# New order tables and PSUM banks for a two-layer streaming encoder on eight cores

**Profile.** One profiled execution on the slowest core, in us unless ns is written; L12 is line 12 of the kernel. 1 busy time (PEld: TensorE's weight loads), 2 busy tenths in 40 slices (PEclk: granted clock), 3 DMA queues, 4 the chain that ended last, 5 costly groups with the idle time before them and its releaser, 6 DMA issues.

```text
span 716.3 us, 20879 instructions; the slowest of 8 cores (711.5 to 716.3 us)
## 1 busy us (share of the span) xinstructions
PE 656.2 (92%) x8363; PEld 484.1 (68%) x8363; DVE 539.3 (75%) x1260; ACT 479.8 (67%) x946; POOL 336.7 (47%) x396
## 2 busy tenths in 40 slices
...
GB/s 186 204 165 116 32 89 56 135 157 80 138 183 65 3 148 96 55 99 89 166 158 227 188 200 163 98 171 96 119 150 119 112 140 67 175 101 118 94 32 86
...
## 3 DMA queue, kind: packets, MB, share of 16 engines
...
q0 software_dynamic: 4432, 16.79, 14.0%
...
## 4 chain that ended last, share of the span: by engine, by line
PE 69%; DVE 16%; ACT 5%; issue 5%; POOL 3%; DMA 1%; SPq 0%; DVEq 0%; ACTq 0%; POOLq 0%
PE psb L665 20%; PE psb L660 13%; PE psb L1025 8%; PE psb L687 7%; DVE t_EA L1409 4%; PE psb L1090 2%; PE psb L889 2%; PE psb L746 1%; PE psb L894 1%; PE psb L822 1%; DVE t_EA L1406 1%; PE psb L1068 1%; PE psb L874 1%; PE psb L761 1%; PE psb L1034 1%
## 5 line engine op out<-in xcount | busy, mean ns | idle before, releaser
L1409 DVE SCALAR_TENSOR_TENSOR t_EA<-psb,t_par,t_EA 128x256 f32<-128x256 f32 x288 | 119.5, 475 | 8.5 <-ACT t_EA L1161 7.9
L687 PE MATMUL psb<-t_EA,t_Wab 128*128 128x259 bf16 x768 | 105.4, 287 | 9.6 <-DMA t_Wab<-wab 4.3
L687 PEld LDWEIGHTS psb<-t_EA,t_Wab 128*128 128x128 bf16 x768 | 74.9, 103 | 28.2 <-DMA t_Wab<-wab 4.5
L1762 POOL TENSOR_TENSOR t_thp<-t_thp,t_EA 128x512 f32<-128x512 f32 (+1 forms) x54 | 63.9, 1183 | 50.5 <-ACT t_thp L1168 47.1
L665 PE MATMUL psb<-t_Wab,t_EA 128*128 128x512 bf16 (+2 forms) x392 | 78.8, 346 | 3.7 <-DVE t_EA L1409 1.3
L660 PE MATMUL psb<-t_xb,t_Wab 128*128 128x128 bf16 (+1 forms) x1088 | 64.7, 218 | 0.8 <-DVE t_DT L1672 0.8
L665 PE MATMUL psb<-t_Wab,t_xb 128*128 128x512 bf16 (+1 forms) x272 | 64.0, 379 | 0.0
L660 PE MATMUL psb<-t_EA,t_Wab 128*128 128x128 bf16 x1024 | 63.1, 219 | 0.3 <-ACT t_EA L1209 0.3
L1783 POOL TENSOR_SCALAR t_rst<-t_st 128x1 f32<-128x1 f32 (+1 forms) x17 | 3.8, 221 | 125.4 <-ACT t_EA L1329 67.1
L660 PEld LDWEIGHTS psb<-t_xb,t_Wab 128*128 128x128 bf16 x1088 | 60.1, 98 | 2.3 <-DVE t_DT L1672 1.3
L660 PEld LDWEIGHTS psb<-t_EA,t_Wab 128*128 128x128 bf16 x1024 | 59.2, 97 | 1.9 <-ACT t_EA L1209 0.8
...
## 6 DMA issues: line engine op xcount, KB each, us to landing
...
t_Wab<-wab POOLq DMA_DIRECT2D x5, 1024.0 KB, 12.1
...
```

The lines of the kernel that those rows point to most:

```text
L687: i = on.at(e.matmul(bank[b][:, 0:259], lhsT=WC(c)[:, j, k, :], rhs=XT[u % 2][:, k, :], start=(k == 0), stop=(k == 7)))
L1409: on.at(e.scalar_tensor_tensor(out=yv[k % 4], in0=bank[bk][:, r:r + 256], scalar=w, in1=yv[k % 4], op0=ALU.mult, op1=ALU.add)).then_inc(dv ...
L1762: on.at(e.tensor_tensor(out=pair_of(thp[:], W), in0=pair_of(thp[:], W), in1=pair_of(yv2(k), W), op=ALU.mult)).then_inc(pool_silu)
```

**Old kernel.**

| what | value |
|---|---|
| median of 3 runs | 718.62 us (717.99 to 813.59) |
| the profiled execution | 717.88 us, span of its slowest core 716.3 us |
| spans of the eight cores | 711.5 to 716.3 us, granted clock 0.978 to 0.983 |
| TensorE (PE) busy | 656.2 us, 92% |
| VectorE (DVE) busy | 539.3 us, 75% |
| ScalarE (ACT) busy | 479.8 us, 67% |
| GpSimd (POOL) busy | 336.7 us, 47% |
| chain that ended last | PE 69%, DVE 16%, ACT 5%, issue 5%, POOL 3% |

**Reference program.**

```python
def ab_layer(h, ...):
    z = rms_norm(h, norm_g) @ w_in
    a_q, a_k, a_v, a_g, b_qkv, b_g, b_beta, b_alpha = split_cols(z, AB_WIDTHS)
    # mixer A: chunk-banded attention with sinks, gated
    q = rms_norm(a_q.reshape(Bn, T, A_HEADS, A_HEAD_DIM), q_norm)
    k = rms_norm(a_k.reshape(Bn, T, A_KV_HEADS, A_HEAD_DIM), k_norm)
    o_a = swa_prompt(q, k, v, sinks)            # or swa_sample, with the cache
    o_a = o_a.reshape(Bn, T, A_WIDTH) * jax.nn.silu(a_g)
    # mixer B: causal conv of 4 taps, SiLU, L2 norm, gated delta rule in triangular blocks
    c, new_hist = causal_conv(b_qkv, conv_hist, conv_w)
    o_b, s_new = gated_delta_rule(bq, bk, bv, beta, g, s0.astype(f32), chunk)
    o_b = rms_norm(o_b, o_norm).astype(h.dtype).reshape(Bn, T, B_WIDTH) * jax.nn.silu(b_g)
    y = h + jnp.concatenate([o_a, o_b], axis=-1) @ w_out

def pool_layer(h, ...):
    z = rms_norm(h, norm_g) @ w_in
    u, gate = z[..., :C_WIDTH], z[..., C_WIDTH:]
    # trailing means over 2/4/8/16 positions minus the token, one map per group of channels
    mixed = jnp.einsum('btgc,gcd->btgd', pooled.reshape(Bn, T, POOL_GROUPS, C_GROUP), w_grp)
    y = h + (mixed * scale * jax.nn.silu(gate)) @ w_out
```

**Modification.** The five order tables and the banks in TensorE's table are replaced; nothing else is. The search that had made the tables in use was carried on from them with another seed. Each table holds the same steps as before (802, 691, 675, 231 and 191 for TensorE, ScalarE, VectorE, GpSimd and SyncE). In TensorE's table 553 steps stand at another place, most by a few places, and 599 have another bank. Below are the heads of the tables, and the end of TensorE's.

```diff
--- before.py
+++ after.py
@@ -47,168 +47,168 @@
...
 ORDER_PE = """
-NB.0:7 NB.1:1 NB.2:5 PC.1.0.0:7 PC.1.0.1:6 PC.1.0.2:1 PC.1.0.3:4 PC.0.0.0:6 PC.1.1.0:3 PC.1.1.1:0 PC.1.1.2:1 PC.1.1.3:4 PC.0.1.0:7
-PC.1.2.0:6 PC.1.2.1:5 PC.1.2.2:4 PC.1.2.3:1 PC.0.2.0:3 PQ.0:2 DT.0.0:3 PK.0:7 PQ.1:6 PK.1:3 PQ.2:0 PK.2:1 AT.0:5 MX:2 MY:2 AS.0.0.0:6
-NB.3:3 NB.4:2 AS.0.0.1:5 AS.0.0.2:6 AS.0.0.3:3 AS.0.0.4:4 AS.0.1.0:0 AS.0.1.1:7 AV.0.0:4 DY2.0:5 AS.0.1.2:3 AS.0.1.3:2 DV.0:1 DG.0.0:0
...
-EP.16.0:5 EG.16.1:0 EM.16.0:1 EP.16.1:6 EO.15.0:7 EO.15.1:3 EM.16.1:4 EO.16.0:0 EO.16.1:7
+NB.0:4 NB.1:7 NB.2:4 PC.1.0.0:5 PC.1.0.1:0 PC.1.0.2:1 PC.1.0.3:6 PC.0.0.0:2 PC.1.1.0:3 PC.1.1.1:1 PC.1.1.2:6 PC.1.1.3:0 PC.0.1.0:5
+PC.1.2.0:1 PC.1.2.1:2 PC.1.2.2:4 PC.1.2.3:0 PQ.0:7 PC.0.2.0:5 PK.0:6 PQ.1:5 DT.0.0:0 PQ.2:1 AT.0:7 MX:0 PK.1:3 PK.2:2 MY:4 AS.0.0.0:4
+AS.0.0.1:6 NB.3:3 NB.4:0 AS.0.0.2:5 AS.0.0.3:3 AS.0.0.4:6 AS.0.1.0:4 AS.0.1.1:7 AV.0.0:5 DY2.0:0 AS.0.1.2:2 DV.0:1 AS.0.1.3:3 AS.0.1.4:4
...
+EG.16.0:2 EP.16.0:3 EG.16.1:0 EP.16.1:6 EO.15.0:7 EM.16.0:0 EO.15.1:4 EM.16.1:2 EO.16.0:3 EO.16.1:0
 """
 ORDER_ACT = """
-NA.0 NB.0 NA.1 NA.2 NB.1 NB.2 CA.1.0.0 CA.1.0.1 CA.1.0.2 CA.1.0.3 CB.1.0.0 PC.0.0.0 CA.0.0.0 CB.1.0.1 CA.0.0.1 CB.0.0.0 CA.0.0.2 CA.0.0.3
...
+NA.0 NA.1 NB.0 NA.2 NB.1 NB.2 CA.1.0.0 CA.1.0.1 CB.1.0.0 CA.1.0.2 CA.1.0.3 PC.0.0.0 CB.1.0.1 CA.0.0.0 CA.0.0.1 CA.0.0.2 CB.0.0.0 CA.0.0.3
...
 ORDER_DVE = """
...
 ORDER_POOL = """
-LD.7 LD.13 LD.0 LD.1 NA.0 NA.1 LD.2 LD.3 NA.2 LD.4 HO.0.0 CB.1.0.0 CB.1.0.1 LD.5 CB.0.0.0 LD.6 HO.0.1 CB.0.0.1 CB.1.1.0 CB.1.1.1 CB.0.1.0
...
+LD.7 LD.2 LD.0 NA.0 LD.13 NA.1 LD.1 LD.3 NA.2 LD.4 HA.2 CB.1.0.0 HO.0.0 LD.5 CB.1.0.1 LD.6 CB.0.0.0 CB.0.0.1 CB.1.1.0 HO.0.1 CB.1.1.1
...
 ORDER_SP = """
-LI.1 LI.3 LI.0 LI.9 LI.2 LI.4 LI.10 LI.7 LI.11 LI.8 NA.1 NA.2 LI.6 LI.12 LI.5 NA.3 NA.5 NA.4 SW.2 MX SW.3 CB.2.0.3 CB.2.1.3 SW.4 SW.5 AC.0
-HO.0.2 NA.6 SK.0 SK.1 RI.2.1 CB.2.2.3 AC.1 RI.2.0 SK.2 RI.2.2 AC.2 CI.1 SK.3 NA.7 CB.3.0.3 CB.3.1.3 NA.8 GI.1 NA.9 GI.0 PK.0 CB.3.2.3
...
+LI.9 LI.1 LI.0 LI.3 LI.2 LI.10 LI.4 NA.1 LI.11 LI.7 LI.6 NA.2 LI.5 LI.8 LI.12 NA.3 NA.5 NA.4 AC.0 MX CI.0 PK.0 SW.2 SW.3 CB.2.0.3 SW.4
...
```

More of the change, by code:

```diff
@@ L54 @@
[L54 to L61, removed]
@@ new lines @@
+LX.0.8:22 PK.4:1 DT.1.1:4 DW.0.0:2 AV.1.1:6 PC.2.1.2:7 AS.2.0.1:3 PC.2.1.3:5 AV.2.0:6 G.2.0:3 G.1.1:4 SW.0:76 PC.2.2.0:5 AS.2.1.0:1 SW.1:
+DY2.1:0 PC.2.2.1:1 AT.3:3 AS.2.1.1:0 SW.2: DG.1.0:0 DV.1:2 NB.5:5 SW.3: DG.1.1:1 AS.3.0.0:4 DK.1.0:03 G.2.1:6 AS.3.0.1:0 DK.1.1:12 SK.0:0
+PC.2.2.2:7 AT.4:4 AV.2.1:6 PC.2.2.3:2 AS.3.1.0:5 AS.3.1.1:3 NB.6:0 L1.1:1 PQ.5:6 PK.5:1 SK.1:5 AV.3.0:7 AC.1:4 LR.1.2:5 PQ.6:3 SK.2:5
+LX.1.2:24 LR.1.4:7 PC.3.0.0:0 LX.1.4:27 AS.4.0.0:5 SK.3:6 AC.2:2 LR.1.8:4 PC.3.0.1:1 PC.3.0.2:7 SO:5 LX.1.8:62 PC.3.0.3:4 LR.1.16:6
@@ new lines @@
+PC.3.1.0:1 LX.1.16:60 PC.3.1.1:2 LR.1.32:6 G.3.0:0 LX.1.32:56 PK.6:4 AV.3.1:7 LC1.1:5 PC.3.1.2:6 PC.3.1.3:1 AS.4.0.1:0 G.4.0:7 LC2.1:0
+DT.2.0:5 AV.4.0:0 AC.3:6 DW.1.0:3 DW.1.1:2 PC.3.2.0:1 PC.3.2.1:4 DT.2.1:5 SA.1.0:27 AS.4.1.0:0 G.3.1:3 SB.1.0:60 AS.4.1.1:7 G.4.1:2
+PC.3.2.2:1 AV.4.1:3 DY2.2:0 AT.5:7 PC.3.2.3:6 NB.7:5 NB.8:3 DG.2.0:4 AS.5.0.0:5 DG.2.1:0 AS.5.0.1:3 AS.5.1.0:5 PC.4.0.0:7 AS.5.1.1:4
+PC.4.0.1:0 DK.2.0:53 SA.1.1:21 DK.2.1:62 SB.1.1:45 AT.6:3 AV.5.0:2 PQ.7:6 L1.2:2 AS.6.0.0:3 AS.6.0.1:1 DV.2:5 LR.2.2:4 PK.7:2 G.5.0:3
@@ new lines @@
+LX.2.2:70 AV.5.1:4 AS.6.1.0:5 AC.4:1 AS.6.1.1:7 PC.4.0.2:0 LR.2.4:5 PC.4.0.3:1 PC.4.1.0:7 LX.2.4:54 AT.7:6 PC.4.1.1:3 G.6.0:2 LR.2.8:1
+PC.4.1.2:0 PC.4.1.3:5 PQ.8:4 AS.7.0.0:7 PC.4.2.0:6 LX.2.8:13 PK.8:2 LR.2.16:7 PC.4.2.1:3 LX.2.16:15 PC.4.2.2:7 LR.2.32:1 G.5.1:5
+LX.2.32:03 AV.6.0:6 PC.4.2.3:1 OC.0.0:0 LC1.2:2 NB.9:4 G.6.1:0 AS.7.0.1:6 NB.10:2 LC2.2:3 AV.6.1:7 AC.5:4 DT.3.0:1 DW.2.0:3 DW.2.1:5
+G.7.0:6 OC.1.0:4 PC.5.0.0:2 SA.2.0:10 PC.5.0.1:7 PC.5.0.2:5 DT.3.1:6 PC.5.0.3:4 PQ.9:0 PC.5.1.0:6 PK.9:2 AS.7.1.0:5 PC.5.1.1:7 SB.2.0:31
@@ new lines @@
+G.8.0:4 PC.5.1.2:5 AS.7.1.1:1 AC.6:3 AT.8:7 O.0.0:1 DY2.3:2 PC.5.1.3:0 AV.7.0:3 DG.3.0:6 DG.3.1:1 PQ.10:2 G.7.1:3 DK.3.0:56 DK.3.1:04
+AS.8.0.0:7 DV.3:5 AV.7.1:1 AS.8.0.1:6 SA.2.1:06 L1.3:1 AS.8.1.0:7 AT.9:4 AS.8.1.1:0 AV.8.0:7 LR.3.2:1 PC.5.2.0:0 SB.2.1:73 LX.3.2:54
+AS.9.0.0:1 PC.5.2.1:6 LR.3.4:4 AS.9.0.1:5 G.8.1:7 AS.9.1.0:5 LX.3.4:43 NB.11:0 AC.7:1 AV.8.1:6 LR.3.8:5 PC.5.2.2:1 PC.5.2.3:4 LX.3.8:50
+NB.12:3 LR.3.16:5 PK.10:7 AS.9.1.1:6 LX.3.16:05 G.9.0:3 LR.3.32:5 PC.6.0.0:0 PC.6.0.1:4 AC.8:2 LX.3.32:16 PC.6.0.2:7 LC1.3:2 PC.6.0.3:1
@@ new lines @@
+PQ.11:6 LC2.3:3 AV.9.0:2 DT.4.0:0 DT.4.1:5 AV.9.1:4 DW.3.0:7 DW.3.1:1 PC.6.1.0:3 PC.6.1.1:0 AT.10:2 G.10.0:7 G.9.1:4 PC.6.1.2:3 PK.11:5
+PC.6.1.3:0 G.10.1:7 AS.10.0.0:2 AS.10.0.1:1 AS.10.1.0:0 PC.6.2.0:3 NB.13:6 DY2.4:2 AV.10.0:4 PC.6.2.1:0 AS.10.1.1:1 NB.14:5 AT.11:6
+PC.6.2.2:2 AC.9:1 DG.4.0:7 AV.10.1:5 PQ.12:1 PC.6.2.3:4 DG.4.1:6 PK.12:0 G.11.0:5 AS.11.0.0:7 PC.7.0.0:3 PC.7.0.1:6 AS.11.0.1:4
+AS.11.1.0:5 PQ.13:2 AC.10:4 AS.11.1.1:5 DK.4.0:73 AT.12:0 PK.13:5 DK.4.1:67 AV.11.0:1 PC.7.0.2:3 AS.12.0.0:0 AS.12.0.1:4 AS.12.1.0:7
@@ new lines @@
+L1.4:6 PC.7.0.3:1 LR.4.2:4 PQ.14:6 AV.11.1:7 O.0.1:0 AS.12.1.1:1 LX.4.2:32 PC.7.1.0:4 LR.4.4:0 PC.7.1.1:5 PK.14:7 LX.4.4:10 PC.7.1.2:3
+AC.11:2 LR.4.8:1 DV.4:4 PC.7.1.3:5 PC.7.2.0:2 LX.4.8:14 G.12.0:0 AV.12.0:1 PC.7.2.1:3 PC.7.2.2:4 G.11.1:1 PC.7.2.3:2 AT.13:3 G.12.1:5
+NB.15:0 NB.16:3 AS.13.0.0:4 AS.13.0.1:2 LR.4.16:0 AS.13.1.0:4 AS.13.1.1:2 PC.8.0.0:3 PC.8.0.1:4 AV.12.1:7 O.1.0:1 PC.8.0.2:0 AV.13.0:5
+PC.8.0.3:2 LX.4.16:34 PQ.15:7 OC.1.1:5 PK.15:4 O.1.1:3 OC.2.0:1 LR.4.32:6 AT.14:2 PQ.16:0 SA.3.0:15 AV.13.1:6 PC.8.1.0:2 PC.8.1.1:4
@@ new lines @@
+AS.16.1.1:5 DG.5.1:7 DK.5.0:04 O.4.1:6 DK.5.1:52 O.5.0:7 E2.0:4 O.5.1:2 L1.5:3 EU.0.0:4 AV.16.0:5 DV.5:6 LR.5.2:1 EG.0.0:0 LX.5.2:13
+SA.4.1:74 E2.1:1 EG.0.1:3 LR.5.4:2 EU.0.1:4 LX.5.4:67 SB.4.1:52 EU.1.0:1 LR.5.8:7 EP.0.0:4 EP.0.1:0 OC.3.1:1 E2.2:2 LX.5.8:54 O.6.0:6
+LR.5.16:3 EM.0.0:2 EM.0.1:7 LX.5.16:15 EG.1.0:4 LR.5.32:2 EU.1.1:5 LX.5.32:21 EO.0.0:7 LC1.5:0 EO.0.1:1 LC2.5:7 EU.2.0:0 DW.5.0:5 DW.5.1:2
+DT.6.0:3 SA.5.0:75 DT.6.1:4 O.6.1:6 EP.1.0:2 EG.1.1:3 SB.5.0:74 AC.15:1 EG.2.0:6 OC.4.0:7 EU.2.1:4 DY2.6:1 EG.2.1:0 DG.6.0:7 EP.1.1:3
@@ new lines @@
+OC.5.1:2 SA.6.0:05 DW.6.1:7 O.9.0:6 DT.7.1:4 EU.5.1:3 O.9.1:6 EM.4.1:0 SB.6.0:27 E2.6:5 EG.5.1:4 DY2.7:1 O.10.0:7 DG.7.0:2 EU.6.0:5
+EG.6.0:0 DG.7.1:7 EP.5.0:1 DK.7.0:35 DK.7.1:46 EO.4.0:1 O.10.1:3 EM.5.0:5 L1.7:4 EO.4.1:2 EP.5.1:4 LR.7.2:0 EG.6.1:6 EM.5.1:1 LX.7.2:73
+SA.6.1:52 EU.6.1:7 SB.6.1:23 EP.6.0:5 DV.7:0 LR.7.4:2 EO.5.0:1 OC.6.0:2 EP.6.1:6 LX.7.4:35 O.11.0:7 LR.7.8:3 O.11.1:4 LX.7.8:52 E2.7:0
+EO.5.1:3 LR.7.16:2 EU.7.0:7 LX.7.16:10 EU.7.1:2 LR.7.32:5 EG.7.0:3 EM.6.0:4 LX.7.32:06 EM.6.1:2 EP.7.0:0 LC1.7:4 EG.7.1:1 OC.6.1:6
@@ new lines @@
+EO.6.0:2 O.12.0:7 LC2.7:4 DT.8.0:0 E2.8:2 DW.7.0:7 DW.7.1:3 EP.7.1:6 DT.8.1:5 EO.6.1:7 EM.7.0:4 EU.8.0:1 SA.7.0:36 EU.8.1:7 EM.7.1:1
+O.12.1:0 EP.8.0:3 SB.7.0:76 EO.7.0:1 EO.7.1:3 DY2.8:4 EG.8.0:6 E2.9:7 EP.8.1:3 DG.8.0:4 EG.8.1:2 DG.8.1:4 DK.8.0:56 EU.9.0:0 EM.8.0:5
+EM.8.1:1 DK.8.1:34 EG.9.0:6 SA.7.1:72 EO.8.0:3 EO.8.1:4 L1.8:2 EG.9.1:5 E2.10:3 LR.8.2:7 EU.9.1:2 LX.8.2:64 SB.7.1:37 EP.9.0:1 EU.10.0:2
+EP.9.1:3 DV.8:4 EG.10.0:1 LR.8.4:4 EG.10.1:7 OC.7.0:2 LX.8.4:56 EU.10.1:0 EP.10.0:5 LR.8.8:3 EM.9.0:7 EM.9.1:2 LX.8.8:40 O.13.0:6 E2.11:3
@@ new lines @@
+LR.8.16:0 O.13.1:4 EU.11.0:5 EU.11.1:4 LX.8.16:56 EO.9.0:1 OC.7.1:0 LR.8.32:4 EO.9.1:7 EP.10.1:3 LX.8.32:42 EM.10.0:1 O.14.0:5 EM.10.1:2
+LC1.8:6 O.14.1:3 LC2.8:6 EP.11.0:2 EO.10.0:7 EG.11.0:0 DW.8.0:2 EO.10.1:7 EM.11.0:1 E2.12:2 EP.11.1:6 SA.8.0:73 EG.11.1:4 EM.11.1:2
+SB.8.0:16 DW.8.1:3 EU.12.0:0 SA.8.1:17 EG.12.0:6 EG.12.1:5 EO.11.0:0 SB.8.1:74 OC.8.0:2 EO.11.1:1 EP.12.0:2 O.15.0:0 O.15.1:3 E2.13:4
+EM.12.0:6 EU.12.1:0 OC.8.1:7 EU.13.0:4 O.16.0:5 EP.12.1:7 O.16.1:6 EM.12.1:0 EP.13.0:3 EU.13.1:2 EG.13.0:1 EP.13.1:6 EO.12.0:4 EO.12.1:2
@@ new lines @@
+PK.1 DY1.0 PQ.2 PK.2 CB.0.2.0 MW AS.0.0.0 AS.0.0.1 CB.0.2.1 AS.0.0.2 AS.0.0.3 AS.0.0.4 NA.5 AS.0.1.0 AS.0.1.1 AS.0.1.2 DY3.0 AS.0.1.3
+AS.0.1.4 AT.1 DG.0.0 NB.5 G.0.0 G.0.1 AS.1.0.0 AS.1.1.0 CA.2.0.0 G.1.0 CA.2.0.1 AT.2 NA.6 PQ.3 CA.2.0.2 PK.3 CA.2.0.3 CB.2.0.0 LX.0.2
+AS.2.0.0 LX.0.4 CA.2.1.0 CA.2.1.1 PQ.4 LX.0.8 DT.1.0 CB.2.0.1 PK.4 DT.1.1 AS.2.0.1 SW.0 CA.2.1.2 CA.2.1.3 CB.2.1.0 DY1.1 G.2.0 SW.1
+AS.2.1.0 G.1.1 CA.2.2.0 SW.2 CA.2.2.1 DY3.1 AS.2.1.1 SW.3 AT.3 CB.2.1.1 NA.7 SW.4 DG.1.0 DG.1.1 AS.3.0.0 AS.3.0.1 G.2.1 CA.2.2.2 NB.6
@@ new lines @@
+CA.2.2.3 AS.3.1.0 CB.2.2.0 AS.3.1.1 NB.7 AT.4 PQ.5 NA.8 PK.5 LX.1.2 CB.2.2.1 LX.1.4 AS.4.0.0 CA.3.0.0 CA.3.0.1 LX.1.8 CA.3.0.2 CA.3.0.3
+CB.3.0.0 LX.1.16 ON.0.0 PQ.6 CA.3.1.0 CA.3.1.1 CB.3.0.1 LX.1.32 G.3.0 LC1.1 CB.3.1.0 PK.6 CA.3.1.2 CA.3.1.3 AS.4.0.1 OB.0.0 G.4.0 LC2.1
+NB.8 DT.2.0 DW.1.0 DW.1.1 CA.3.2.0 CA.3.2.1 DT.2.1 AS.4.1.0 SA.1.0 CB.3.1.1 G.3.1 DY1.2 AS.4.1.1 CB.3.2.0 G.4.1 AT.5 CA.3.2.2 CA.3.2.3
+AS.5.0.0 SB.1.0 DG.2.0 AS.5.0.1 AS.5.1.0 AS.5.1.1 DG.2.1 DY3.2 CA.4.0.0 SA.1.1 NA.9 CB.3.2.1 CA.4.0.1 AT.6 PQ.7 NB.9 AS.6.0.0 AS.6.0.1
@@ new lines @@
```

(16 more changed lines are left out.)

215 lines of the change are left out of this document (80 added, 135 removed).

**Effect.** Run time went up by 0.96%.

| | before | after |
|---|---|---|
| time, median | 718.62 us | 725.51 us (723.88 to 727.02) |
| ratio | 1 | 1.0096, 95% interval 1.0082 to 1.0110 |
| the profiled execution | 717.88 us | 725.14 us |
| spans of the eight cores | 711.5 to 716.3 us, mean 714.4 | 717.6 to 723.6 us, mean 721.7 |

The new tables make the kernel 6.9 us (1.0%) slower. The time lies within the range of the prediction, on the other side of its point: 1 us of gain was forecast.

What follows compares the result with a forecast made beforehand. The prediction took TensorE as the bound, working 656 us of a 716 us span with the same matmuls before and after. Its terms summed to -1 us in 718.6; it forecast 717.5 us, range 711 to 727.

Steps and rivals of the forecast that it cites:

- 60 us of idle time: TensorE, whole kernel: 36 us in the first 72 us, 11 between 90 and 180, 4 in the next 180, 9 after 680.
- the sum of -1 us: Whole kernel: start and key projections, 90 to 360 us and the tail together give -1 us in 718.6.
- the strongest way to a much slower kernel: 90 to 540 us: five or six late buffers, stored tiles or banks, 2 to 4 us each; about 735 us.
- the granted clock: TensorE: named with idle time as what a new order can give or take; no size given.
- Its own terms: Start: first projection up to 2 us later, square of tile 1 about 1 us back, key projections 1 to 2 us gain.
- 0, with 3 us either way: 90 to 360 us: VectorE busy 94%; bank changes make or close waits of some tenths; counted 0, 3 us either way.
- The tail behind 680 us: End of the kernel: same last tiles and same dependences, so 0.

**Why the prediction was wrong.**

1. **The main step that failed: that nothing could be lost where TensorE had no idle time.** The prediction listed 60 us of idle time, found next to none between 360 and 680 us, and gave that stretch no term in the sum of -1 us. It named a buffer, a stored tile or a bank that comes late only as the strongest way to a much slower kernel, with five or six places of 2 to 4 us. A stretch that is full is one in which every late transfer shows. The new kernel lost 4.7 to 5.4 us behind 406 us, of the 7.8 to 8.4 us by which TensorE ended later in its traces, in places of that kind but smaller. With the tables of before from about 380 us on, it lost 0.7 us there, and the kernel took 722.6 us instead of 725.5.

2. **The main cause of the outcome** is therefore in the stretch behind 406 us, and its largest known part is DMA starts that moved in SyncE's table. Stores and loads of 2.2 MB start from 408.0 to 411.6 us, together with the last weight loads of GpSimd, which start at nearly the same time as before. On core 4 bnd (the bands of the pooling) lands 8.2 us after its start instead of 6.1, wgrp (the group maps) 13.4 instead of 9.1, woc (the output projection) 21.4 instead of 16.4. TensorE then waits up to 1.9 us for bnd, on five of eight cores in one trace and three in the other (waits over 0.35 us), and up to 0.9 us for wgrp. With SyncE's starts of this stretch in another order and nothing else changed, the landings were 5.1, 7.9 and 13.5 us, both waits were gone on all cores, and 3.0 us were lost behind 406 us, so the burst is worth 1.7 to 2.4 us of the 4.7 to 5.4. The landings and waits show this; the time (723.05 us) is only 1.6 to 1.7 us better by the ratios, whose intervals overlap. The prediction had no word on SyncE's table.

   What the two traces of the new kernel show behind 406 us, as means of the six cores with all records: waits for bnd and wgrp 1.0 and 0.6 us; for a load of v that starts at 501 instead of 480 us, 0.6 and 0.8 us; the stall of point 3, 0.9 us in both; two waits for VectorE that every core has, 0.6 us at about 452 us (L822, behind L1650) and 0.4 us (L665, behind L1664); and about 0.4 and 0.2 us for 3.4 us at the low clock on two cores and on one. The remaining 1.2 to 1.5 us are not traced to a place. The two waits for VectorE stay with the DMA starts reordered and are absent with the tables of before: they belong to the order of the steps and the banks.

3. **A second part of the same stretch is TensorE's own instruction fetch.** On five cores of the new kernel in one trace, and four in the other, TensorE stood 0.4 to 2.9 us at matmul 4,882 and resumed 2.3 to 2.5 us behind the start of a 16 KB packet on the instruction queue. This stall stayed when the DMA burst was taken out and when another step stood at that place. In the kernel before no core has it, but with the new tables up to about 380 us and those of before behind, four cores had it (0.5 to 1.3 us), and with DMA starts bunched in the kernel before, two cores. So it belongs neither to the new tail nor to its burst alone; what decides is how late the packet starts (in the first trace at matmul 4,825 to 4,879 instead of 4,796 to 4,820), and why it does is not settled. The page "Runtime: NRT & Kernel Launch" of the Trainium skill, section "Terms", says that an engine's instruction memory is refilled in blocks of 16 KiB; the trace agrees, with 66 packets of 16,384 bytes on queue 8.

4. **The start: the sum had -1 us, the traces show +2 us by 100 us, and what was missing is the granted clock.** The prediction named the clock as something that an order can change and gave it no term. Its own terms came as said: attention's first matmul started at 66.9 us instead of 68.1 us on core 4, and the waits around it fell by 1.5 us. But at 71 us the kernel was only level or 0.7 us ahead, and in the next 306 matmuls, the same in both kernels, it lost 2.0 us in one trace and 2.9 us in the other. TensorE waited 0.6 to 0.8 us in all there, before and after. What differs is the time at the low level of the clock: 7.6 us before, 12.4 and 14.5 us after, as means of the six cores. Over the 66 cores with all records in the eleven traces, these 306 matmuls take 26.5 us plus 0.39 us for each microsecond at the low level, to within 0.4 us, with the old start and with the new. The 4.8 and 6.9 us more thus make 1.9 and 2.7 us, which is the whole loss. The seven traces with the new start have 9.4 to 14.5 us at the low level there, the four with the start of before 7.6 to 8.8. The new start thus brings more of it, by an amount that differs from run to run; why is not settled. With the new tables up to 120 us alone, the kernel took 721.1 us, 2.7 us more than the kernel before by the ratio.

5. **90 to 360 us: "0, with 3 us either way" held as a band and hid two terms.** The wait of 2.7 us of a decay step (L822) for VectorE at 177 us is gone in the new tables, which wins 1.4 to 1.7 us. Against that stand 2.6 to 2.7 us between 188 and 300 us, from single waits such as 1.1 us for the taps of the convolution and twice 0.5 us at 288 to 295 us. From 100 to 406 us the sum is +1 us.

6. **The tail behind 680 us: 0, right.** TensorE is 8.3 us behind at 572 us and 8.4 us at the end.

The total: about 2 us at the start, 1 us in the middle and 5 us behind 406 us make 8.4 us in the profiled execution. The measured 6.9 us is that of the slowest core of each run, whose spans scatter by 5 to 10 us over the eight cores, so that parts which add up in the traces add up to less in the times. That the time still fell into the range is luck: neither the loss at the start nor that behind 406 us was in the sum.
